# SSM preparation: the step size inside the exponent, and one product per head

**Trace summary.** The page is one execution under the profiler, slowest core; times in us unless marked ns, Lnnn a source line. Parts: engine busy times, 40 slices in busy tenths (PEclk is TensorE's granted clock), DMA queues, the critical chain, the costliest instruction groups (busy, mean ns, idle before and its releaser), DMA issues.

```text
span 3850.1 us, 68479 instructions
## 1 busy us (share of the span) xinstructions
PE 3656.9 (95%) x29057; PEld 3442.9 (89%) x29057; DVE 2040.8 (53%) x2522; ACT 1088.9 (28%) x1952; POOL 639.8 (17%) x698
## 2 busy tenths in 40 slices
PE   7999999999899899899989999999998998899998
PEld 5999999999888776899989999999997886588998
DVE  5531454233478776585375224523325877856743
ACT  3211121122345462332122111112224456342311
POOL 1110111122400234100011111112233003510000
PEclk8999999999899999999999999999998999999999
DMA  6332223233621387752333232323336114776422
GB/s 242 110 106 92 87 87 92 84 126 111 250 60 35 121 284 258 244 162 88 103 105 109 87 109 87 93 87 103 115 122 222 51 41 166 259 252 188 139 91 93
DMA packets 361201, 506.51 MB, mean 132 GB/s; under 512 B 82528, under 2 KB 284872, under 8 KB 357968
## 3 DMA queue, kind: packets, MB, share of 16 engines
q1 hardware_dynamic: 309880, 375.22, 29.9%
q0 software_dynamic: 35040, 103.09, 8.8%
q10 hardware_dynamic: 16000, 24.12, 1.9%
HBM read 330.62 MB, written 171.73 MB: 130 GB/s over the span
## 4 chain that ended last, share of the span: by engine, by line
PE 70%; DVE 9%; issue 9%; DMA 3%; SPq 3%; DVEq 3%; ACT 2%; POOL 1%; ACTq 0%; POOLq 0%
PE PSUM L828 10%; PE PSUM L829 10%; PE PSUM L830 10%; PE PSUM L1356 4%; PE PSUM L1358 4%; PE PSUM L1357 4%; PE PSUM L1635 4%; PE PSUM L1470 3%; PE PSUM L1457 2%; PE PSUM L1767 2%; PE PSUM L1769 2%; PE PSUM L1768 2%; PE PSUM L1436 1%; PE PSUM L1437 1%; SPq L690 1%
## 5 line engine op out<-in xcount | busy, mean ns | idle before, releaser
L828 PE MATMUL PSUM<-h_hi,w_hi 128*128 128x384 f32 x2304 | 772.0, 335 | 4.4 <-ACT conv_in L1941 1.8
L830 PE MATMUL PSUM<-h_hi,w_lo 128*128 128x384 f32 x2304 | 770.5, 334 | 0.0
L829 PE MATMUL PSUM<-h_lo,w_hi 128*128 128x384 f32 x2304 | 770.3, 334 | 0.0
L828 PEld LDWEIGHTS PSUM<-h_hi,w_hi 128*128 128x128 f32 x2304 | 433.1, 188 | 9.2 <-issue 9.1
L829 PEld LDWEIGHTS PSUM<-h_lo,w_hi 128*128 128x128 f32 x2304 | 433.0, 188 | 0.0
L830 PEld LDWEIGHTS PSUM<-h_hi,w_lo 128*128 128x128 f32 x2304 | 433.0, 188 | 0.0
L2323 POOL DMA_DIRECT2D proj_d<-leave x140 | 132.1, 944 | 1377.8 <-DVE leave L2654 540.0
L1356 PE MATMUL PSUM<-h_hi,w_hi 128*128 128x384 f32 x960 | 325.1, 339 | 0.0
L1357 PE MATMUL PSUM<-h_lo,w_hi 128*128 128x384 f32 x960 | 321.2, 335 | 0.0
L1358 PE MATMUL PSUM<-h_hi,w_lo 128*128 128x384 f32 x960 | 321.2, 335 | 0.0
L2760 DVE TENSOR_REDUCE row_max<-PSUM 128x1 f32<-128x1152 f32 x128 | 173.5, 1355 | 96.4 <-PE PSUM L1437 96.2
(11 more groups left out here) (404 smaller groups left out, 7326.5 us busy)
## 6 DMA issues: line engine op xcount, KB each, us to landing
proj_d<-leave POOLq DMA_DIRECT2D x140, 512.0 KB, 3.9
w_raw<-in_w_in SPq DMA_DIRECT2D x54, 1024.0 KB, 5.5
gdn_tile_d<-g_out SPq DMA_DIRECT2D x18, 1536.0 KB, 7.4
wide_br<-proj_d SPq DMA_DIRECT2D x48, 576.0 KB, 4.6
xs<-ssm_tok_d SPq DMA_DIRECT2D x32, 640.0 KB, 5.8
ssm_tok_d<-x_rest SPq DMA_DIRECT2D x36, 512.0 KB, 3.5
w_in<-in_w_in SPq DMA_DIRECT2D x16, 1024.0 KB, 6.3
av_t<-gdn_tile_d SPq DMA_DIRECT2D x28, 512.0 KB, 5.6
```

What stands on the lines that cost most here:

```text
L828: pe.matmul(dst, wh, x_hi[:, k, lo:hi], start=(k == 0), stop=False)
L829: pe.matmul(dst, wh, x_lo[:, k, lo:hi], start=False, stop=False)
L830: last = pe.matmul(dst, wl, x_hi[:, k, lo:hi], start=False, stop=(k == kt - 1))
```

**Starting point.**

| | before |
|---|---|
| time, median of 3 runs | 3855.45 us (3854.82 to 3856.01) |
| profiled execution | 3851.78 us |
| its span | 3850.1 us |
| PE busy | 3656.9 us, 95% |
| DVE busy | 2040.8 us, 53% |
| ACT busy | 1088.9 us, 28% |
| POOL busy | 639.8 us, 17% |

**Computes.**

```python
dt = jax.nn.softplus(c_dt.reshape(b, t, 2, SSM_HEADS) + lp['ssm_dt_bias'])
da = dt * (-jnp.exp(lp['ssm_a_log']))
y_f, ss_f = ssd_scan(c_x * dt[:, :, 0, :, None], da[:, :, 0], c_b, c_c, s_ssm0[:, 0])
y_b, ss_b = ssd_scan(rev(c_x * dt[:, :, 1, :, None]), rev(da[:, :, 1]), rev(c_b), rev(c_c), s_ssm0[:, 1])
y = y_f + rev(y_b) + lp['ssm_d'][:, None] * c_x
...
# in ssd_scan, within a chunk
acum = jnp.cumsum(ac, axis=-1)
lmat = jnp.exp(jnp.where(lower, acum[..., :, None] - acum[..., None, :], -jnp.inf))
cb = jnp.einsum('bclgn,bcsgn->bcgls', cc, bc)
y_diag = jnp.einsum('bcgls,bcgrls,bcsgrp->bclgrp', cb, lmat, xc)
```

**Change tried.** The logarithm of the step size dt is computed beside the projections (with one Newton step), split in two parts, turned into rows and stored (steprow_d). It is added to the exponents by 32 more rows of the same matmul, so that the exponential contains dt. Since both directions then multiply the same x, their exponentials are added, the sum is multiplied by cb once, and one matmul per head and half of the rows replaces two. The exponentials are now taken in the order of halves of the heads, both directions in each. x_dt and its products go away.

```diff
# projections: ScalarE
+                    if run == D_SUMS:
+                        act.wait_ge(decay_term, l * 3 + 2)
+                        act.activation(dec["u"][:, :, 16:48], dec["neg"][:, :, 16:48], ACT.Ln)
+                        act.drain()
+                        act.activation(dec["poly"][:, :, 16:48], dec["u"][:, :, 16:48], ACT.Exp, scale=-1.0).then_inc(decay_exp, 1)
...
-                        act.activation(ssm_rows[0:64, 4], bank(6, P)[0:64], ACT.Copy).then_inc(row_made, 1)
+                        act.activation(ssm_rows[0:64, 4], bank(6, P)[0:64], ACT.Copy)
+                        act.activation(step_rows[:, 0:3], bank(6, 3 * P, P).rearrange("p (c n) -> p c n", n=P), ACT.Copy)
+                        act.activation(step_rows[:, 3], bank(7, P), ACT.Copy)
+                        act.activation(step_rows[0:64, 4], bank(7, P, P)[0:64], ACT.Copy).then_inc(row_made, 1)
# projections: VectorE
+                        dve.wait_ge(decay_exp, l * 3 + 2)
+                        steps = D["poly"][:, :, 16:48]
+                        dve.tensor_tensor(steps, D["neg"][:, :, 16:48], steps, ALU.mult)
+                        dve.drain()
+                        dve.scalar_tensor_tensor(steps, steps, -1.0, D["u"][:, :, 16:48], ALU.add, ALU.add)
...
# projections: SyncE
+                sp.dma_start(flat_steps[0:512].rearrange("(c p) n -> p c n", p=P), step_rows[:, 0:4].bitcast(F32)).then_inc(row_out, 16)
+                sp.dma_start(flat_steps[512:576], step_rows[0:64, 4].bitcast(F32)).then_inc(row_out, 16)
# preparation: TensorE
-                    pe.wait_ge(sp_w, n * 4 + 2 + 2 * half)
+                    pe.wait_ge(sp_w, n * 2 + 1 + half)
                     for h in range(8 * half, 8 * half + 8):
-                        for d in range(2):
-                            for part in HALVES:
-                                dst = PSUM[part, h * SP_:(h + 1) * SP_]
-                                last = pe.matmul(dst, w_ssm[d][:, h, part], x_dt[p][d][:, h], start=d == 0, stop=d == 1)
+                        for part in HALVES:
+                            last = pe.matmul(PSUM[part, h * SP_:(h + 1) * SP_], w_ssm[:, h, part], xt[p][:, h * SP_:(h + 1) * SP_], start=True, stop=True)
                     last.then_inc(sp_y, 1)
...
-                def exponents(t, d):
+                def exponents(t, half):
...
-                    for half in range(2):
-                        if t or d:
-                            pe.wait_ge(sp_e, n * 4 + 2 * d + half - 1)
+                    for d in range(2):
+                        if t or half:
+                            pe.wait_ge(sp_e, n * 4 + 2 * half + d - 1)
# preparation: ScalarE
-                    act.wait_ge(sp_cb, n * 2 + 1)
                     act.activation(xt[p][:, 0:512], PSUM[:, 0:512], ACT.Copy).then_inc(out_ready, 1)
-                    for d in range(2):
-                        for half in range(2):
-                            act.wait_ge(sp_d, n * 4 + 2 * d + half + 1)
+                    for half in range(2):
+                        for d in range(2):
+                            act.wait_ge(sp_d, n * 4 + 2 * half + d + 1)
...
# preparation: GpSimd
+                    pool.dma_start(s_col[d][64:96], steprow_d[t, d]).then_inc(s_in[d], 16)
...
-                        pool.wait_ge(sp_d, (l * NT + t) * 4 - 2 + 2 * d)
+                        pool.wait_ge(sp_d, (l * NT + t) * 4 - 1 + d)
# preparation: VectorE
-                    times_dt(t, 0).then_inc(sp_cb, 1)
...
-                    dve.wait_ge(out_ready, n * 2 + 1)
-                    times_dt(t, 1)
-                    dve.drain()
                     dve.wait_ge(sp_dx, n)
                     for half in range(2):
+                        hs = slice(8 * half, 8 * half + 8)
+                        for d in range(2):
+                            dve.wait_ge(sp_e, n * 4 + 2 * half + d + 1)
...
+                        dve.tensor_tensor(e_ssm[0][:, hs], e_ssm[0][:, hs], e_ssm[1][:, hs], ALU.add)
                         if t:
                             y_sum(t - 1, half)
-                        hs = slice(8 * half, 8 * half + 8)
-                        for d in range(2):
-                            dve.wait_ge(sp_e, n * 4 + 2 * d + half + 1)
-                            dve.tensor_tensor(w_ssm[d][:, hs], e_ssm[d][:, hs], again(cb[p][:, half], 8), ALU.mult).then_inc(sp_w, 1)
+                        dve.drain()
+                        dve.tensor_tensor(w_ssm[:, hs], e_ssm[0][:, hs], again(cb[p][:, half], 8), ALU.mult).then_inc(sp_w, 1)
```

More of the change, by code:

```diff
@@ L148, in backbone_kernel @@
         ssmrow_d = dram("ssmrow_d", [NT, 2, 2 * SH, P])
+        steprow_d = dram("steprow_d", [NT, 2, 2 * SH, P])
         gdn_tile_d = dram("gdn_tile_d", [NT, P, 6, 512])
@@ L263, in backbone_kernel @@
         conv_in = [place(a, f"conv_in{n}", [P, CW]) for n in range(2)]
+        at_step = list(a)
         conv_out = [place(a, f"conv_out{n}", [P, CW]) for n in range(2)]
@@ L278, in backbone_kernel @@
         xin = [place(a, f"xin{n}", [P, 12, P]) for n in range(2)]
-        xt = [place(a, f"xt{n}", [P, 1280]) for n in range(2)]
+        a[1] += 5120
+        xt = [None, place(a, "xt1", [P, 1280])]
         e_ssm = [place(a, f"e_ssm{d}", [P, SH, P]) for d in range(2)]
-        w_ssm = [place(a, f"w_ssm{d}", [P, SH, P]) for d in range(2)]
-        a2 = fresh([a[1], 0, ACTV[2]])
+        w_ssm = place(a, "w_ssm", [P, SH, P])
+        xt[0] = place(a, "xt0", [P, 1280])
+        a2 = fresh([ACTV[0] + 55296, 0, ACTV[2]])
         s_row = [place(a2, f"s_row{d}", [P, SH, P], F32R) for d in range(2)]
@@ L287, in backbone_kernel @@
         cb = [place(a2, f"cb{n}", [P, SG, P]) for n in range(2)]
-        x_dt = [[place(a2, f"x_dt0{d}", [P, SH, SP_]) for d in range(2)]]
+        a2[1] += 8192
         d_x = [None, place(a2, "d_x1", [P, SH, SP_])]
@@ L292, in backbone_kernel @@
         a2 = [WT[0] + 36864, WT[0] + 36864, WT[2]]
-        x_dt.append([place(a2, f"x_dt1{d}", [P, SH, SP_]) for d in range(2)])
+        a2[1] += 8192
         d_x[0] = place(a2, "d_x0", [P, SH, SP_])
@@ L451, in backbone_kernel @@
         r_diag = place(at_tmp, "r_diag", [P, NT, P])
+        step_hl = place(at_step, "step_hl", [P, NT, 2, 2, SH], F32R)
+        step_rows = place(at_step, "step_rows", [P, 5, P], F32R)
         PSUM = ctx.enter_context(nc.psum_tensor("PSUM", [P, 4096], F32))
@@ L930, in _ @@
                 sp.dma_start(flat_rows[512:576], ssm_rows[0:64, 4].bitcast(F32)).then_inc(row_out, 16)
-                sp.wait_ge(row_out, l * 80 + 80)
+                flat_steps = steprow_d.rearrange("t d r n -> (t d r) n")
+                sp.dma_start(flat_steps[0:512].rearrange("(c p) n -> p c n", p=P), step_rows[:, 0:4].bitcast(F32)).then_inc(row_out, 16)
+                sp.dma_start(flat_steps[512:576], step_rows[0:64, 4].bitcast(F32)).then_inc(row_out, 16)
+                sp.wait_ge(row_out, l * 112 + 112)
                 sp.sem_inc(waits_held, 1)
@@ L1055, in _ @@
                 sp.sem_inc(waits_held, 1)
-                sp.wait_ge(sp_w, (l + 1) * NT * 4)
+                sp.wait_ge(sp_w, (l + 1) * NT * 2)
                 sp.sem_inc(waits_held, 1)
@@ L1300, in decay_products @@
                         pe.sem_inc(waits_held, 1)
-                        pe.transpose(bank(6, P)[0:64], ssm_cols[:, 4 * P:4 * P + 64], ident).then_inc(decay_prod, 1)
+                        pe.transpose(bank(6, P)[0:64], ssm_cols[:, 4 * P:4 * P + 64], ident)
+                        for c in range(3):
+                            pe.transpose(bank(6, P, (c + 1) * P), step_cols[:, c * P:c * P + P], ident)
+                        pe.transpose(bank(7, P), step_cols[:, 3 * P:4 * P], ident)
+                        pe.transpose(bank(7, P, P)[0:64], step_cols[:, 4 * P:4 * P + 64], ident).then_inc(decay_prod, 1)
+                step_cols = step_hl[:].rearrange("p t d s h -> p (t d s h)").bitcast(F32)
                 ssm_cols = ssm_hl[:].rearrange("p t d s h -> p (t d s h)").bitcast(F32)
@@ L1537, in next_columns @@
                         last.then_inc(mod_used, 1)
-                def exponents(t, d):
+                def exponents(t, half):
                     n = l * NT + t
-                    if d == 0:
+                    if half == 0:
                         for e in range(2):
-                            pe.wait_ge(s_in[e], (n + 1) * 32)
-                    for half in range(2):
-                        if t or d:
-                            pe.wait_ge(sp_e, n * 4 + 2 * d + half - 1)
+                            pe.wait_ge(s_in[e], (n + 1) * 48)
+                    for d in range(2):
+                        if t or half:
+                            pe.wait_ge(sp_e, n * 4 + 2 * half + d - 1)
                         for c in range(2):
                             hs = slice(8 * half + 4 * c, 8 * half + 4 * c + 4)
-                            dst = bank(3 + 2 * half + c)
+                            dst = bank(3 + 2 * d + c)
```

(67 more changed lines are left out.)

**Estimate beforehand.** No engine full: a chain through TensorE, ScalarE and VectorE bounds the intra-chunk loop, TensorE its end. Gains of 3.5 us (steady tiles), 4 and 2.5 us (ends), less 2 us (projections): 8 us gained, 3847.5 us, range 3838 to 3857.

**Effect.** The edit hardly moved the run time (+0.31%).

The changed kernel took 3868.9 us (median of nine runs, 3864.49 to 3875.06) against 3857.98 us for the kernel before (median of nine): a ratio of 1.0031 with a 95% interval of 1.0021 to 1.0040, some 12 us slower. A second set of runs gave 1.0034 (1.0021 to 1.0046).

A forecast was written before the change was run, and what follows sets the result against it.

The forecast's parts named there:

- The steady tile: Intra-chunk part of the SSM scan: 11.2 us a tile against 11.46, 0.25 us for some 14 steady tiles, 3.5 us gained.
- the halved matmuls: TensorE in each intra-chunk tile: loses half of 128 small matmuls, about 2 us per tile, little of it on the chain.
- The strongest way to slower: Intra-chunk tiles: drains and the two-exponential wait add 0.5 us each, late row stores delay the next stage; 3862 us; slower 0.08.
- The end of the stage: End of the intra-chunk part, bounded by TensorE: last 128 matmuls (3.9 us) halve; 4 us gained in first layer, 2.5 in second.
- The projection part: Projections, beside a full TensorE: logarithm, extra transposes, copies and stores of rows cost 2 us in all.

**Why the prediction was wrong.**

The forecast was 8 us faster, 3847.5 us with a range of 3838 to 3857; the kernel became some 12 us slower. The main cause is TensorE's clock, worth some 9 us: the change takes half of the products into y from TensorE, which then stands idle for 3.1 us ahead of the transposes of each steady tile of the second layer, where it was 1.3 us before (and for 1.5 to 1.6 us in the first layer's, where it was not idle there before). The granted clock then falls to half in every second tile, in some, or in all, for most of 4 us and in the worst profile for some 7. With the products repeated so that they fill the stretch (1.26 us idle, 0.7 in the first layer), and all else as changed, the kernel took 3859.8 us against 3868.9 us. The clock over whole executions says the same: 0.969 to 0.974 in 15 runs of the changed kernel, 0.975 to 0.979 in 33 of the kernel before, 0.976 to 0.979 in 11 with the products repeated. The second cause is the work added in the projections, some 5 us where 2 were put in; it is measured with that part alone added to the kernel before (3861.5 us).

- **The steady tile.** The prediction summed a tile from the rows of one engine after the other: 2.0 us to the first copy of x, 1.2 of copies, 1.95 for two exponentials, then addition, sum, product, x_rest, addition and sum on VectorE, 11.2 us in place of 11.46. At the full clock this was right: 11.26 us. The step that failed is the silent one, that the first 2.0 us (transposes, cb) and the exponents' matmuls would keep their durations once TensorE had less to do. They did not: ten transposes took 1.64 us in place of 1.28, up to 2.37 in the worst profile, and the second layer's steady tiles took 11.3 to 13.65 us. The prediction counted the halved matmuls as off the chain, and so as free; it did not ask what TensorE does while it waits. The row that could have raised the question was the granted clock by slices in the profile of before: it read 8 tenths in three of the 40 slices and 9 in the others, and all three were among the nine in which TensorE was less than 90% busy.
- **The strongest way to slower**, as it was named, was drains and the wait for two exponentials, half a microsecond a tile, ending at 3862 us. The tile did grow by about that (a mean of 11.8 us in the second layer of the first profile, some 0.4 more than before), but for another reason: the same VectorE order at the full clock was 0.2 us shorter than before.
- **The end of the stage.** 4 and 2.5 us were expected from the halved last products. From the last tile's first copy of x to the scan it took 15.7, 17.1 and 15.6 us in the first layer against 19.4, and 15.9 to 16.0 against 17.4 in the second: 2.3 to 3.8 and 1.4 to 1.5 us gained. Right in kind, sized too high.
- **The start of the stage** was left out. Between the first copies of x of the second and the third tile it took 16.0 to 17.6 us in the second layer against 15.4. The rows of one direction's decays are loaded for the next tile only when both halves of the exponents are made, later than before. With the added row loads alone, in the old order, it stayed at 15.4; in the new order without them it was 17.2, but there the third tile's transposes ran at half clock too (2.36 us). With the products repeated, TensorE waited 7.24 us for a load of the step's rows in that place, where it had waited 4.46 before. So the new order is needed for this loss; how it divides between late loads, the added load and the clock is not shown.
- **The projection part.** 2 us were put in for the logarithm, the transposes, the copies, the stores and the loads of the new rows; by its time, the kernel before with these alone added was 0.0014 of the whole (0.0005 to 0.0023) longer, some 5 us. Its trace shows 0.77 us a layer on the path in the projections, 1.5 in all; where the rest lies is open.

What adds up, and what stays open: by the times, the clock cost some 9 us (4 to 14, an estimate from the two ratios' intervals) and the projection part some 5 (2 to 9). Against them stands what the new preparation gains at the full clock, where the prediction had 10 us: 3.5 us by one profile of each kernel (224.6 against 228.1 us, with the products repeated and before). That makes some 11 of the 12 us. Single profiles add up less well, since the fall differs between executions: the preparation took 226.9, 232.7 and 242.2 us in three of the changed kernel. Outside the preparation, the span was 3628.0 to 3638.7 us in five profiles of kernels with the projection part and 3616.9 to 3624.5 in three without it, so the rest of its cost seems to lie in stages that the change doesn't touch. In which, single profiles can't tell: the gated delta net of the second layer took 98.7 us before and 103.6, 99.7 and 100.5 us in the three profiles of the changed kernel.

On the clock the Trainium skill, "TensorE: Matmul & The Clock Gate", Part 1, says that the gate has two states, half rate and full, that half is the default and that activity releases it. The trace agrees on the two states: the window of 2 us that lies almost wholly in a slow stretch reads 0.52, those on either side of the stretch 1.00, and the exponents' matmuls follow each other after 0.43 and 0.23 us. The same section calls the number of slow matmuls at a kernel's start variable from run to run of one kernel; that the falls within a loop vary too is what the three profiles of the changed kernel show, with second layers of 112.6, 115.8 and 124.8 us.

**What to carry to other kernels.**

When a change takes work from TensorE, and TensorE then waits longer for another engine in each turn of a loop, look at the idle stretches that remain before booking the work as saved: here 1.5 to 1.8 us more of idleness per turn cost more than everything else in the change gained. A cheap test is to issue the same matmuls again into the stretch: if the program gets faster with more work and the granted clock comes back up (0.972 to 0.977 here), it was the clock. And take more than one profile of a loop whose clock falls, since which turns it hits differs from one execution to the next.

**What the runs showed of the hardware.**

- Idle stretches of 1.26 to 1.32 us once a tile, in the second layer's loops of 11.3 and 11.5 us, left the granted clock at 1.00 through all steady tiles. Stretches of 2.5 to 3.2 us there let it fall to half in some or all of them, and so did 1.5 to 1.6 us in the first layer of the changed kernel, where other matmuls, for the next layer, stand ahead of the stretch.
- The length of that stretch alone doesn't say which tile is hit: with 3.05 to 3.13 us of idleness in every tile, every second tile fell in one execution; with 3.04 to 3.06 us, six tiles in a row did in another, at 13.64 to 13.66 us each. What decides between the two patterns is not shown.
- A logarithm ahead of an exponential costs ScalarE two table loads of 1.28 us beside two operations of 0.45 us. ScalarE had stood idle for 11.35 us shortly before, so that it had time to spare; what came through on the path, with the transposes and the rest, is 0.77 us a layer.
